# A hybrid encoder layer on 8 cores: the query weights' last chunk and the first expert gathers exchange places in SBUF

## The chip, the cores and the metric

The kernel runs on the 8 cores of one Trainium2 chip. Every core computes the output rows of 64 of the 512 tokens and exchanges nothing with the others while it runs. The metric is the device time of the slowest core in microseconds (us), as the median of several executions.

## The reference

One layer is computed: an embedding LayerNorm, a projection split among windowed attention and a Hyena branch of two long convolutions, a group norm and an output product with a second LayerNorm, and then PEER, a retrieval of single-neuron experts. The last part, which the change touches, is cut to this:

```python
q = (hf @ wq).reshape(T, PEER_HEADS, PEER_QDIM)          # 2048 x 2048 weights, 8 heads
s1 = q[..., :128] @ subkeys[0].T ; s2 = q[..., 128:] @ subkeys[1].T
v1, i1 = top_k(s1, 16) ; v2, i2 = top_k(s2, 16)
sc, ci = top_k(v1[..., :, None] + v2[..., None, :], 16)  # over 256 candidates
e = i1[ci // 16] * 128 + i2[ci % 16] ; g = softmax(sc)   # 128 experts for each token
a = einsum('tkd,td->tk', U[e], h)
out = einsum('tk,tkd->td', g * gelu(a), V[e])
h = layer_norm(alpha * h + out)
```

## The kernel before

The work of a core comes in stages: the filters' spectra, the projections and attention, the long convolutions (`LongConvs`), the output product (`Mixing`), the second norm (`SecondNorm`), and then routing and experts (`Routing`, `Experts`). All of them share one SBUF whose places are laid out by hand; `at["work"]`, `at["w_out"]`, `at["Y"]`, `at["v"]`, `at["x1"]` and others are byte offsets, and tiles of a later stage lie on tiles of an earlier one. Semaphores say when a place is free.

**The query weights.** `peer_wq` is 16.8 MB, cut into 16 pieces of 1 MB, numbered 0 to 15. Four pieces make a chunk, and chunk g gives the queries of heads 2g and 2g+1. TensorE multiplies by chunk 0 in `Routing.first_chunk` (weights split into a high part `wq_hi` and a low part `wq_lo`) and by chunks 1 to 3 in `Routing.chunk` (line 1623). At the end of each chunk the semaphore `routing.used` rises by one. Pieces 12 to 15 (chunk 3) load into `w_out`, where `wq_hi` stands until chunk 0 is used, so the SyncE queue (SP), which runs its list in order, holds them back until `used` is 1.

**Routing.** After chunk g, ScalarE copies the query rows out (line 1664), TensorE turns them and scores them, and VectorE picks (`Routing.pick`). `picks` holds 64 columns, 16 for each g; every row of the 128 partitions stands for one token and one half of the heads. For g = 0 the first 8 picks are handed out before the other 8. ScalarE works in a fixed order: `routing.scalar(1)` stands behind the weight of pair 0, `routing.scalar(2)` behind that of pair 3, and `routing.scalar(3)` behind that of pair 5.

**The gathers.** GpSimd (POOL) issues one indirect DMA for each pick column: 128 rows of 16 KB (an expert's row of U and of V together, a "pair"), 2.10 MB. There are 60 pairs, and then four columns in smaller parts. POOL issues them strictly in order (`gather_pair`), each after its place is free (`slot_free`). VectorE computes `dot(n)` (line 1890) on the landed pair n, ScalarE makes its weight (lines 1914 and 1917), and VectorE adds the weighted V row (`add(n)`, line 1940, which raises `summed`). There are 7 places of 32 KB a partition: `x1`, `work0`, `work1`, `work2`, `v`, `w_out0`, `w_out1`. `work1` and `work2` lie where chunk 1 stands, `v` where half of chunk 2 stands, and the two `w_out` places where chunk 3 stands. The order of use is in `slot`, and what a first use waits for is in `slot_free`:

```python
elif self.slot(n) >= len(self.early):
    pool.wait_ge(self.routing.used, 3 if self.slot(n) == len(self.early) else 4)
elif n >= 2:
    pool.wait_ge(self.routing.used, 2)
```

So pairs 0 to 7 run twice over `x1`, `work0`, `work1`, `work2`; pair 8 takes `v` when `used` is 3, pair 9 takes `w_out0` when `used` is 4, and from then on each place is used again every 7 pairs.

Of the kernel before, what the change touches and what calls it, by code (L numbers as in the profile page):

```python
# [27 lines left out]
P = 128  # L28
D = 2048
# [17 lines left out]
WB = 2 * HALF  # L47
# [11 lines left out]
KB = 1024  # L59


class Scope(ExitStack):
# [3 lines left out]
    def __init__(self, nc, at, prefix="", last=False):  # L66
        super().__init__()
        self.prefix, self.last = prefix, last
        self.nc, self.at, self.base = nc, int(at), -(-nc.sbuf_base // 64) * 64
# [1687 lines left out]
class Experts:  # L1757
# [11 lines left out]

    LATE = PAIRS - 4  # L1770

    def __init__(self, s, late, sums, small, early, later, last_u, acc, h1, routing, consts):
        self.early, self.later, self.last_u = early, later, last_u
        self.acc, self.h1, self.routing, self.consts = acc, h1, routing, consts
        self.X = late.sb("last_rows", [P, D // 2])
        self.gain = late.sb("norm2_gain", [P, D // 2])
        self.bias = late.sb("norm2_bias", [P, D // 2])
        self.out = sums.sb("expert_sums", [P, 2, D])
        self.dots = small.sb("expert_dots", [P, PICKS])
        self.weights = small.sb("expert_weights", [P, PICKS])  # L1780
        self.pair_weights = small.sb("expert_pair_weights", [P, len(self.ON_TENSOR), OWN])
        self.last_index = small.sb("last_pick_index", [P, 4])
        self.last_picks = small.sb("last_pick_rows", [P, 3, 4], U32)
        self.half_fold = small.sb("half_fold", [P, P])
        self.half_apart = small.sb("half_apart", [P, P])
        self.stats = small.sb("norm2_stats", [P, 2, 6])
        self.mv = small.sb("norm2_half_meanvar", [P, 2])
        self.both = small.sb("norm2_meanvar", [P, 3])
        self.std = small.sb("norm2_std", [P, 2])
        self.rstd = small.sb("norm2_rstd", [P, 1])  # L1790
        self.eps = small.sb("norm2_eps", [P, 1])
        self.landed = [s.sem(f"pair_landed{i}") for i in range(len(early) + len(later))]
        self.u_landed = [s.sem(f"last_u_landed{i}") for i in range(4)]
        self.v_landed = [s.sem(f"last_v_landed{i}") for i in range(3)]
        self.dotted = s.sem("dots_ready")
        self.gelued = s.sem("gelu_ready")
        self.weighted = s.sem("weights_ready")
        self.summed = s.sem("pairs_summed")
        self.begun = s.sem("sums_begun")
        self.quarters = s.sem("last_row_added")  # L1800
        self.pairs_ready = s.sem("pair_weights_ready")
        self.last_gelued = s.sem("last_gelu_ready")
        self.on_tensor = s.sem("rows_used_by_tensor")
        self.quarter_landed = [s.sem(f"last_row_landed{q}") for q in range(4)]
        self.last_split = s.sem("last_picks_ready")
        self.folded = s.sem("sums_folded")
        self.params_landed = s.sem("norm2_params_landed")
        self.halves_set = s.sem("norm2_halves_set")
        self.half_ready = s.sem("norm2_half_ready")
        self.both_ready = s.sem("norm2_both_ready")  # L1810
        self.var_ready = s.sem("norm2_var_ready")
        self.std_ready = s.sem("norm2_std_ready")
        self.gained = s.sem("norm2_gained")
        self.ready = s.sem("norm2_ready")

    def slot(self, n):

        n_early, n_late = len(self.early), len(self.later)
        if n < 2 * n_early:
            return n % n_early  # L1820
        return n_early + (n - 2 * n_early) % (n_early + n_late) if (n - 2 * n_early) % (n_early + n_late) < n_late \
            else (n - 2 * n_early) % (n_early + n_late) - n_late

    def place(self, n):
        at = self.slot(n)
        return self.early[at] if at < len(self.early) else self.later[at - len(self.early)]

    def uses(self, n):

# [2 lines left out]
    def slot_free(self, pool, n):  # L1832

        before = [m for m in range(n) if self.slot(m) == self.slot(n)]
        if before:
            pool.wait_ge(self.summed, before[-1] + 1)
        elif self.slot(n) >= len(self.early):
            pool.wait_ge(self.routing.used, 3 if self.slot(n) == len(self.early) else 4)
        elif n >= 2:
            pool.wait_ge(self.routing.used, 2)  # L1840

    def gather_pair(self, pool, a, n):
        self.slot_free(pool, n)
# [205 lines left out]
def mixing_and_experts_stage(nc, at, a, v_tok, x1_tok, x2, mixT, gain, attn_halves, consts, dft, G, dft_landed,  # L2049
# [3 lines left out]
    with Scope(nc, 0, last=True) as s, ExitStack() as scopes:  # L2053

        def place(name):
            return scopes.enter_context(Scope(nc, at[name]))

        acc = s.ps("mixing_acc", [P, 8, 512])
        idft = place("idft").sb("idft", [P, TT, T])
        Y = place("Y").sb("output_spectrum", [P, HY // UNIT, 2, 2, 2, UNIT])  # L2060
        convs = LongConvs(s, place("work"), dft, idft, G, Y, acc, v_tok, x1_tok, dft_landed, g_landed)

        rows_late = [place("w_out").sb("w_out_rows", [P, 4, D]), place("more_w_out").sb("more_w_out_rows", [P, 2, D])]
        w_out = [rows_late[0][:, k, :] for k in range(4)] + [rows_late[1][:, k, :] for k in range(2)]
# [4 lines left out]
        late = place("work")  # L2069
# [3 lines left out]
        h1 = late.sb("h1", [P, D])  # L2073
        late.at = at["work"] + 32 * KB
        spare = late.sb("wq_in_work", [P, D])
        x1 = place("G").sb("h1_centred", [OWN, D])
# [1 line left out]
        free.at = at["v"] - 5 * P  # L2078
        second = SecondNorm(s, mid, free, mixing, acc, x1, h1, hT, parts, consts)

        in_G, in_Y, in_w_out = (place(name).sb(f"wq_in_{name}", [P, n, WB])
                                for name, n in (("G", 2), ("Y", 4), ("w_out", 4)))
        wq = [in_Y[:, i, :] for i in range(4)]
        wq += [spare[:, :], w_out[4], w_out[5], w_out[7]]
        wq += [tile[:, i, :] for tile in (in_G, in_w_out) for i in range(tile.shape[1])]
        wq = [block.rearrange("p (x c) -> p x c", x=4) for block in wq]

        in_v = place("v").sb("wq_in_v", [P, 4, 2, 512])
# [4 lines left out]
        small = place("mixT")  # L2093
        routing = Routing(s, small, place("attn_halves"), acc, mixing, second, wq, in_Y, wq_hi, wq_lo, consts)

        early = [place("x1").sb("expert_pair_x1", [P, 2, D])]
        rows = place("work")
        rows.at = at["work"] + 16 * KB
        early += [rows.sb(f"expert_pair_work{i}", [P, 2, D])[:, :, :] for i in range(3)]
        later = [place("v").sb("expert_pair_v", [P, 2, D])]  # L2100
        ends = place("w_out")
        later += [ends.sb(f"expert_pair_w_out{i}", [P, 2, D]) for i in range(2)]
        last_u = [tile[:, x, :] for tile in (place("idft").sb("last_u_idft", [P, 2, D]), place("G").sb("last_u_G", [P, 2, D]))
                  for x in range(2)]
        sums = place("Y")
        sums.at = at["Y"] + 16 * KB
        experts = Experts(s, place("Y"), sums, small, early, later, last_u, acc, h1, routing, consts)
        chain = s.sem("late_chain")
        block = s.enter_context(nc.Block())

        @block.sync
        def _(sp):
            def load_w_out(*ks):
                for k in ks:
# [24 lines left out]
            load_w_out(7)
            load_wq(9)  # L2140

            sp.wait_ge(convs.multiplied, 2 * LongConvs.NP)
            load_wq(11)

            sp.wait_ge(mixing.back_ready, 2)
            load_wq(0, 1, 2, 3)
            routing.load(sp, a)

            sp.wait_ge(mixing.out_ready, 4)
            load_wq(5, 6, 7)  # L2150

            sp.wait_ge(second.turned, 4)
            load_wq(10)

            sp.wait_ge(routing.used, 1)
            load_wq(12, 13, 14, 15)

            sp.wait_ge(routing.used, Routing.NH)
            experts.load_params(sp, a)
            experts.store(sp, a["out"], stored)  # L2160
# [296 lines left out]
```

## Time and profile before

| | |
|---|---|
| median of 3 runs | 1006.06 us (1005.94 to 1008.04) |
| profiled execution | 1006.36 us |
| span of its slowest core (core 4) | 1004.8 us |
| spans of the 8 cores | 990.3 to 1004.8 us |
| busy over the span, core 4 | TensorE 60%, VectorE 69%, ScalarE 27%, GpSimd 23% |
| DMA of core 4 | 238.54 MB, of which 134.22 MB by indirect gathers |

The span goes from the first to the last instruction of a core; the profiled execution's own time is 1.56 us longer than that of core 4. "DMA share" in a row is the mean busy share of the core's 16 DMA engines, and GB/s is what they moved. An operation's idle time stands in brackets behind it with what released it.

### The profile page before, as it was taken

How to read it: one execution, taken by the hardware profiler on the slowest of the kernel's cores; microseconds unless marked ns; L12 is line 12 of the kernel's file. 1: busy time of each engine (PE TensorE's matmuls, PEld its weight loads, DVE VectorE, ACT ScalarE, POOL GpSimd, SP SyncE). 2: the span in 40 equal slices, each digit the busy share in tenths (PEclk: the TensorE clock that was granted, in tenths of full speed). 3: DMA queues.
4: the chain of work that ended last, by engine and by line, in shares of the span. 5: the costliest groups of instructions: out<-in, count | busy, mean ns of one | idle time of the engine just before them, and what ended most of it. 6: DMA issues, size and time to landing. Idle time of an engine off the chain costs nothing.

```text
span 1004.8 us, 9554 instructions; the slowest of 8 cores (990.3 to 1004.8 us)
## 1 busy us (share of the span) xinstructions
PE 598.1 (60%) x2702; PEld 449.0 (45%) x2702; DVE 689.8 (69%) x960; ACT 275.2 (27%) x503; POOL 235.9 (23%) x181
## 2 busy tenths in 40 slices
PE   5788878999999999999999987500000000000004
PEld 3577668888778777778863642100000000000001
DVE  5789845554544556559785646897789778977866
ACT  1577634533433444320013132110011001100000
POOL 2355540000000000037551011141114110515410
PEclk9999989999999999999999998855555555555556
DMA  8636355654435336558355489999999999999994
GB/s 215 150 134 183 125 156 191 201 167 160 134 126 168 116 105 199 198 199 295 126 197 207 154 290 334 327 343 344 339 351 350 345 343 344 347 338 351 347 339 159
DMA packets 40968, 238.54 MB, mean 237 GB/s; under 512 B 5449, under 2 KB 10889, under 8 KB 28628
## 3 DMA queue, kind: packets, MB, share of 16 engines
q0 software_dynamic: 9968, 134.22, 38.5%
q1 hardware_dynamic: 30948, 103.70, 32.1%
q8 instruction: 23, 0.38, 0.2%
q14 instruction: 29, 0.24, 0.1%
HBM read 227.95 MB, written 9.96 MB: 237 GB/s over the span
## 4 chain that ended last, share of the span: by engine, by line
DMA 31%; PE 11%; DVE 9%; issue 5%; ACT 1%; DVEq 0%; ACTq 0%; POOLq 0%
DMA expert_pair_work<-peer_uv,picks 14%; DMA expert_pair_w_out<-peer_uv,picks 7%; DMA expert_pair_x<-peer_uv,picks 6%; DMA expert_pair_v<-peer_uv,picks 3%; DVE expert_sums L1940 3%; PE mixing_acc L1413 2%; PE mixing_acc L1251 2%; PE mixing_acc L1262 2%; PE mixing_acc L1623 1%; DVE products L1290 1%; DVE imaginary_part L1288 1%; DVE mixing_acc L1276 1%; DVE mixing_acc L1277 1%; DVE mixing_acc L1289 1%; PE mixing_acc L1355 1%
## 5 line engine op out<-in xcount | busy, mean ns | idle before, releaser
L244 PE MATMUL mixing_acc<-ones_sb 128*128 128x128 f32 x60 | 8.7, 299 | 323.8 <-DVE expert_sums L1940 323.8
L244 PEld LDWEIGHTS mixing_acc<-ones_sb 128*128 128x128 f32 x60 | 8.1, 210 | 324.8 <-issue 324.6
L889 PE MATMUL in_acc<-h0T_split,in_w_split 128*128 128x512 f32 (+1 forms) x320 | 121.2, 379 | 8.0 <-DVE in_w_split L146 4.7
L146 DVE TENSOR_TENSOR in_w_split<-raw_weights,in_w_split 128x1024 fp32r<-128x1024 f32 x86 | 101.7, 1221 | 34.2 <-ACT in_w_split L140 34.0
L891 PE MATMUL in_acc<-h0T_split,in_w_split 128*128 128x512 f32 (+1 forms) x320 | 120.8, 378 | 0.0
L890 PE MATMUL in_acc<-h0T_split,in_w_split 128*128 128x512 f32 (+1 forms) x320 | 120.8, 377 | 0.0
L140 ACT ACTIVATE in_w_split<-raw_weights 128x1024 fp32r<-128x1024 f32 x88 | 89.0, 1052 | 29.6 <-DMA raw_weights<-w_in 27.2
L1309 POOL TENSOR_TENSOR products<-products,imaginary_part 128x512 f32<-128x512 f32 x15 | 19.1, 1274 | 320.3 <-DVE products L1290 320.3
L1890 DVE SCALAR_TENSOR_TENSOR expert_pair_work<-expert_pair_work,h 128x2048 f32<-128x2048 f32 x27 | 61.9, 2291 | 36.6 <-DMA expert_pair_work<-peer_uv,picks 36.6
L1914 ACT ACTIVATE expert_weights<-expert_dots 128x1 f32<-128x1 f32 x60 | 12.2, 203 | 272.2 <-DVE expert_pair_work L1890 126.9
L889 PEld LDWEIGHTS in_acc<-h0T_split,in_w_split 128*128 128x128 f32 x320 | 61.1, 191 | 21.1 <-issue 10.6
L520 PE MATMUL filter_spectrum_acc<-taps_sum_difference,filter_dft 128*128 128x256 f32 x256 | 62.7, 393 | 7.6 <-DVE spectrum_piece L620 7.6
L891 PEld LDWEIGHTS in_acc<-h0T_split,in_w_split 128*128 128x128 f32 x320 | 61.1, 191 | 10.2
L890 PEld LDWEIGHTS in_acc<-h0T_split,in_w_split 128*128 128x128 f32 x320 | 61.0, 191 | 10.2
L1848 POOL DMA_INDIRECT expert_pair_work<-peer_uv,picks x27 | 37.3, 1381 | 120.4 <-DVE expert_sums L1940 112.8
L1940 DVE SCALAR_TENSOR_TENSOR expert_sums<-expert_pair_work,expert_weights,expert_sums 128x2048 f32<-128x2048 f32 x27 | 63.4, 2348 | 0.8 <-ACT expert_weights L1917 0.8
L1031 DVE TENSOR_TENSOR edges<-edge_taps,in_acc 128x7 f32<-128x7 f32 x16 | 2.6, 162 | 87.0 <-ACT conv L1122 87.0
L1251 PE MATMUL mixing_acc<-v_tok,dft 128*128 128x256 f32 x256 | 56.1, 379 | 1.1 <-PEq L768 1.1
L520 PEld LDWEIGHTS filter_spectrum_acc<-taps_sum_difference,filter_dft 128*128 128x128 f32 x256 | 48.4, 195 | 17.5 <-issue 11.3
L1251 PEld LDWEIGHTS mixing_acc<-v_tok,dft 128*128 128x128 f32 x256 | 48.6, 190 | 7.9 <-issue 1.3
L1890 DVE SCALAR_TENSOR_TENSOR expert_pair_w_out<-expert_pair_w_out,h 128x2048 f32<-128x2048 f32 x16 | 36.7, 2293 | 17.3 <-DMA expert_pair_w_out<-peer_uv,picks 17.3
L1122 ACT ACTIVATE conv<-in_acc,tap_bias,taps 128x512 f32<-128x512 f32 x16 | 12.4, 777 | 100.3 <-PE in_acc L891 100.3
(326 smaller groups left out, 1329.1 us busy)
## 6 DMA issues: line engine op xcount, KB each, us to landing
raw_weights<-w_in SPq DMA_DIRECT2D x88, 512.0 KB, 5.7
spectra<-spectrum_piece SPq DMA_DIRECT2D x16, 512.0 KB, 3.1
filter_spectrum<-spectra SPq DMA_DIRECT2D x16, 512.0 KB, 4.8
h<-x SPq DMA_DIRECT2D x4, 1024.0 KB, 12.0
w_out_rows<-w_out SPq DMA_DIRECT2D x4, 1024.0 KB, 8.0
wq_in_Y<-peer_wq SPq DMA_DIRECT2D x4, 1024.0 KB, 10.5
wq_in_w_out<-peer_wq SPq DMA_DIRECT2D x4, 1024.0 KB, 11.6
w_pairs<-f_w SPq DMA_DIRECT2D x8, 256.0 KB, 7.5
```

Of the source, the lines that this page charges most:

```text
L140: act.activation(self.part(i, 0), self.raw[:, i % RAW, :], ACT.Copy).then_inc(self.hi_ready, 1)
L146: engine.tensor_tensor(self.part(i, 1), self.raw[:, i % RAW, :], self.part(i, 0).bitcast(F32), ALU.subtract).then_inc(self.lo_ready[i % 2], 1)
L520: mm = pe.matmul(piece_ps[:, i % 2, par, part * UNIT:(part + 1) * UNIT], dft[:, 2 * par + x, at:at + P], sums[:, u % 2, part, 2 * par + x, :],
L889: pe.matmul(out, hi, xs[:, 0, k, 0:cols], start=k == 0, stop=False)
L890: pe.matmul(out, hi, xs[:, 1, k, 0:cols], start=False, stop=False)
L891: mm = pe.matmul(out, lo, xs[:, 0, k, 0:cols], start=False, stop=k == KC - 1)
L1251: mm = pe.matmul(out[:, q, :], self.dft[:, 2 * par + x, part * 2 * P + j * P:part * 2 * P + (j + 1) * P], self.z_tok[:, 2 * par + x, self. ...
L1262: mm = pe.matmul(out[:, b, :], self.idft[:, f, b * P:(b + 1) * P], self.Y[:, c, f % 2, f // 2, b // 2, :], start=f == 0, stop=f == 3)
L1413: return pe.matmul(self.out(q), self.mix[:, k, :, :].rearrange("p h t -> p (h t)"), self.w[k][:, q * 512:(q + 1) * 512], start=False, stop ...
L1848: pool.indirect_dma_start(self.place(n).rearrange("p x c -> p (x c)"), None, a["peer_uv"], bass.IndirectOffsetOnAxis(self.routing.picks[:, ...
L1890: return dve.scalar_tensor_tensor(row, row, 1.0, self.h1[:, :], ALU.mult, ALU.mult, accum_out=self.dots[:, n:n + 1]).then_inc(self.dotted, 1)
L1940: dve.scalar_tensor_tensor(sums, self.place(n)[:, 1, :], self.weights[:, n:n + 1], sums, ALU.mult, ALU.add).then_inc(self.summed, 1)
```

## The change

Pieces 12 and 13 now go into `work`, 16 KB behind its start, where the convolutions' products stood. SP issues them behind the loads of chunk 0 and of the subkeys, once `convs.y_ready` is 16 (the last output spectrum is written). Pieces 14 and 15 go into `Y`, where `wq_lo` stands, and are issued when `used` is 1, as before. The 7 gather places are the same 7, but with other neighbours: `w_out0` and `w_out1` are now free when `used` is 1, `work0` only when `used` is 4, because pieces 12 and 13 stand in it. The order of the first uses is x1, w_out0, w_out1, work1, work2, v, then x1 again, then work0, and from there each place again every 7 pairs.

```diff
+    FREE_AFTER = (0, 1, 1, 2, 2, 3, 4)
...
     def slot(self, n):
-        n_early, n_late = len(self.early), len(self.later)
-        if n < 2 * n_early:
-            return n % n_early
-        return n_early + (n - 2 * n_early) % (n_early + n_late) if (n - 2 * n_early) % (n_early + n_late) < n_late \
-            else (n - 2 * n_early) % (n_early + n_late) - n_late
+        if n < 6:
+            return n
+        return {6: 0, 7: 6}[n] if n < 8 else self.slot(n - len(self.pairs))
...
         if before:
             pool.wait_ge(self.summed, before[-1] + 1)
-        elif self.slot(n) >= len(self.early):
-            pool.wait_ge(self.routing.used, 3 if self.slot(n) == len(self.early) else 4)
-        elif n >= 2:
-            pool.wait_ge(self.routing.used, 2)
+        elif n >= 1:
+            pool.wait_ge(self.routing.used, self.FREE_AFTER[self.slot(n)])
...
-        in_G, in_Y, in_w_out = (place(name).sb(f"wq_in_{name}", [P, n, WB])
-                                for name, n in (("G", 2), ("Y", 4), ("w_out", 4)))
+        in_G, in_Y, in_Y_end = (place(name).sb(f"wq_in_{label}", [P, n, WB])
+                                for name, label, n in (("G", "G", 2), ("Y", "Y", 4), ("Y", "Y_last", 2)))
+        work0 = place("work")
+        work0.at = at["work"] + 16 * KB
+        in_work0 = work0.sb("wq_in_work0", [P, 2, WB])
...
-        wq += [tile[:, i, :] for tile in (in_G, in_w_out) for i in range(tile.shape[1])]
+        wq += [tile[:, i, :] for tile in (in_G, in_work0, in_Y_end) for i in range(2)]
...
+        work_pairs = [rows.sb(f"expert_pair_work{i}", [P, 2, D]) for i in range(3)]
+        v_pair = place("v").sb("expert_pair_v", [P, 2, D])
+        pairs = [x1_pair, *w_out_pairs, *work_pairs[1:], v_pair, work_pairs[0]]
...
             load_wq(0, 1, 2, 3)
             routing.load(sp, a)
+            sp.wait_ge(convs.y_ready, 2 * LongConvs.NP)
+            load_wq(12, 13)
+
             sp.wait_ge(mixing.out_ready, 4)
             load_wq(5, 6, 7)
...
             sp.wait_ge(routing.used, 1)
-            load_wq(12, 13, 14, 15)
+            load_wq(14, 15)
```

Two places show the order. The first is POOL's list of gathers from pair 0 on (the names end in a buffer's number). Before:

```order
110 L1848 DMA expert_pair_x1_4128<-peer_uv,picks_4122 128x4096
111 L1848 DMA expert_pair_work0_4129<-peer_uv,picks_4122 128x4096
112 L1848 DMA expert_pair_work1_4130<-peer_uv,picks_4122 128x4096
113 L1848 DMA expert_pair_work2_4131<-peer_uv,picks_4122 128x4096
114 L1848 DMA expert_pair_x1_4128<-peer_uv,picks_4122 128x4096
115 L1848 DMA expert_pair_work0_4129<-peer_uv,picks_4122 128x4096
116 L1848 DMA expert_pair_work1_4130<-peer_uv,picks_4122 128x4096
117 L1848 DMA expert_pair_work2_4131<-peer_uv,picks_4122 128x4096
118 L1848 DMA expert_pair_v_4132<-peer_uv,picks_4122 128x4096
119 L1848 DMA expert_pair_w_out0_4133<-peer_uv,picks_4122 128x4096
```

The same place of POOL's list in the changed kernel:

```order
110 L1845 DMA expert_pair_x1_4129<-peer_uv,picks_4123 128x4096
111 L1845 DMA expert_pair_w_out0_4130<-peer_uv,picks_4123 128x4096
112 L1845 DMA expert_pair_w_out1_4131<-peer_uv,picks_4123 128x4096
113 L1845 DMA expert_pair_work1_4133<-peer_uv,picks_4123 128x4096
114 L1845 DMA expert_pair_work2_4134<-peer_uv,picks_4123 128x4096
115 L1845 DMA expert_pair_v_4135<-peer_uv,picks_4123 128x4096
116 L1845 DMA expert_pair_x1_4129<-peer_uv,picks_4123 128x4096
117 L1845 DMA expert_pair_work0_4132<-peer_uv,picks_4123 128x4096
```

The place that waits for `used` 3 (`v`) moved from the ninth gather to the sixth, and the first that waits for `used` 4 from the tenth (`w_out0`) to the eighth (`work0`).

The second is SP's list, from chunk 0's loads (`wq_in_Y`) to the last piece. Before, where `wq_in_w_out` is pieces 12 to 15:

```order
74 L2119 DMA wq_in_Y<-peer_wq 128x2048 x4
75 L1589 DMA subkeysT<-subkeysT 128x2x128
76 L1590 DMA iota_4126<-iota 128x16
77 L2119 DMA more_w_out_rows<-peer_wq 128x2048 x2
78 L2119 DMA w_out_rows_dft<-peer_wq 128x2048
79 L2119 DMA wq_in_G<-peer_wq 128x2048
80 L2119 DMA wq_in_w_out<-peer_wq 128x2048 x4
```

In the changed kernel, where `wq_in_work` is pieces 12 and 13 and `wq_in_Y_last` is 14 and 15:

```order
74 L2120 DMA wq_in_Y<-peer_wq 128x2048 x4
75 L1589 DMA subkeysT<-subkeysT 128x2x128
76 L1590 DMA iota_4127<-iota 128x16
77 L2120 DMA wq_in_work_4106<-peer_wq 128x2048 x2
78 L2120 DMA more_w_out_rows<-peer_wq 128x2048 x2
79 L2120 DMA w_out_rows_dft<-peer_wq 128x2048
80 L2120 DMA wq_in_G<-peer_wq 128x2048
81 L2120 DMA wq_in_Y_last<-peer_wq 128x2048 x2
```

Two of the four loads moved ahead, behind `iota` and in front of chunk 1's.

## Rows read from the trace of the kernel before

**Rows 1.** The page, busy tenths of the DMA engines in 40 slices.
```profile
DMA  8636355654435336558355489999999999999994
```

**Rows 2.** Spans and mean granted TensorE clock of two cores.
```profile
core 4: 1004.8 us, clock 0.815
core 5: 995.7 us, clock 0.819
```

**Rows 3.** Windows of core 4: busy of each engine, granted clock, DMA share, GB/s.
```profile
549.00:566.00 17.00, 15.47 (x47) 7.85 (x48) 10.81 (x10) 2.34 (x3) 0.20 (x1) 1.00 0.01 1
...
581.00:592.00 11.00, 11.00 (x64) 6.84 (x63) 6.85 (x33) 6.87 (x8) 0.00 (x0) 1.00 0.98 333
592.00:594.00 2.00, 2.00 (x6) 0.63 (x5) 1.58 (x8) 0.00 (x0) 1.67 (x2) 1.00 0.58 246
594.00:596.00 2.00, 2.00 (x6) 0.69 (x5) 1.47 (x9) 0.21 (x1) 0.39 (x1) 1.00 0.69 176
596.00:600.00 4.00, 4.00 (x10) 1.10 (x8) 0.65 (x3) 1.47 (x3) 0.00 (x0) 1.00 1.03 373
600.00:610.00 10.00, 2.10 (x14) 1.64 (x14) 3.40 (x3) 2.65 (x5) 1.87 (x2) 0.74 0.98 324
610.00:620.00 10.00, 10.00 (x22) 3.06 (x21) 6.80 (x6) 1.38 (x5) 0.94 (x1) 0.92 0.99 342
620.00:630.00 10.00, 8.32 (x30) 3.00 (x29) 8.39 (x7) 2.06 (x6) 3.70 (x2) 1.00 0.97 329
630.00:640.00 10.00, 10.00 (x25) 3.17 (x24) 6.96 (x7) 0.80 (x4) 1.87 (x2) 1.00 1.00 338
...
700.00:800.00 100.00, 0.00 (x0) 0.00 (x0) 83.67 (x89) 11.41 (x38) 21.84 (x16) 0.50 0.99 346
...
980.00:990.00 10.00, 5.91 (x17) 2.15 (x18) 9.61 (x6) 1.98 (x4) 0.00 (x0) 0.50 0.85 334
```

**Rows 4.** Timeline of SP's DMA issues, core 4.
```profile
537.87 0.52 SPq L1590 DMA_DIRECT2D iota<-iota  x1
...
579.51 2.43 SPq L2119 DMA_DIRECT2D wq_in_w_out<-peer_wq  x4
```

**Rows 5.** Timeline of POOL's gathers, core 4 (pairs 0, 2, 3, 8, 9).
```profile
592.02 1.11 POOL L1848 DMA_INDIRECT expert_pair_x<-peer_uv,picks  x1 [42.83 <-DVE picks L1746]
...
601.03 0.94 POOL L1848 DMA_INDIRECT expert_pair_work<-peer_uv,picks  x1 [6.65 <-PE mixing_acc L1623]
602.28 0.94 POOL L1848 DMA_INDIRECT expert_pair_work<-peer_uv,picks  x1 [0.30 <-issue]
...
633.99 0.94 POOL L1848 DMA_INDIRECT expert_pair_v<-peer_uv,picks  x1 [0.30 <-issue]
641.77 0.94 POOL L1848 DMA_INDIRECT expert_pair_w_out<-peer_uv,picks  x1 [6.85 <-PE mixing_acc L1623]
```

**Rows 6.** Timeline of TensorE, core 4: chunk 2 (two rows) and chunk 3.
```profile
609.69 7.98 PE L1623 MATMUL mixing_acc<-wq_in_v,h_turned 128*64 128x512 f32 x16
617.50 7.03 PE L1623 MATMUL mixing_acc<-wq_in_G,h_turned 128*64 128x512 f32 x16
...
627.10 13.90 PE L1623 MATMUL mixing_acc<-wq_in_w_out,h_turned 128*64 128x512 f32 x32
```

**Rows 7.** Timeline of VectorE (DVE), core 4: the dots of pairs 0 and 3.
```profile
602.59 2.29 DVE L1890 SCALAR_TENSOR_TENSOR expert_pair_x<-expert_pair_x,h 128x2048 f32<-128x2048 f32 x1 [4.50 <-DMA expert_pair_x<-peer_uv,picks]
...
621.66 2.29 DVE L1890 SCALAR_TENSOR_TENSOR expert_pair_work<-expert_pair_work,h 128x2048 f32<-128x2048 f32 x1 [0.43 <-DMA expert_pair_work<-peer_uv,picks]
```

**Rows 8.** Timeline of ScalarE, core 4: pair 3's weight, chunk 2's rows.
```profile
624.35 0.30 ACT L1917 ACTIVATE expert_weights<-expert_weights,gates 128x1 f32<-128x1 f32 x1
624.69 0.59 ACT L1664 ACTIVATE query_rows<-mixing_acc 64x512 f32<-64x512 f32 x1
```

**Rows 9.** Windows of core 5, columns as in rows 3.
```profile
592.00:596.00 4.00, 4.00 (x10) 1.10 (x8) 0.46 (x3) 1.27 (x3) 0.00 (x0) 1.00 1.03 422
```

**Rows 10.** Timeline of TensorE, core 3: chunk 3.
```profile
624.50 15.15 PE L1623 MATMUL mixing_acc<-wq_in_w_out,h_turned 128*64 128x512 f32 x32
```

More of the change, by code:

```diff
@@ L1770, with __init__ @@
     LATE = PAIRS - 4
-    def __init__(self, s, late, sums, small, early, later, last_u, acc, h1, routing, consts):
-        self.early, self.later, self.last_u = early, later, last_u
+    FREE_AFTER = (0, 1, 1, 2, 2, 3, 4)
+    def __init__(self, s, late, sums, small, pairs, last_u, acc, h1, routing, consts):
+        self.pairs, self.last_u = pairs, last_u
         self.acc, self.h1, self.routing, self.consts = acc, h1, routing, consts
@@ L1791, in __init__ @@
         self.eps = small.sb("norm2_eps", [P, 1])
-        self.landed = [s.sem(f"pair_landed{i}") for i in range(len(early) + len(later))]
+        self.landed = [s.sem(f"pair_landed{i}") for i in range(len(pairs))]
         self.u_landed = [s.sem(f"last_u_landed{i}") for i in range(4)]
@@ L1816, in slot @@
     def slot(self, n):
-        n_early, n_late = len(self.early), len(self.later)
-        if n < 2 * n_early:
-            return n % n_early
-        return n_early + (n - 2 * n_early) % (n_early + n_late) if (n - 2 * n_early) % (n_early + n_late) < n_late \
-            else (n - 2 * n_early) % (n_early + n_late) - n_late
+        if n < 6:
+            return n
+        return {6: 0, 7: 6}[n] if n < 8 else self.slot(n - len(self.pairs))
     def place(self, n):
-        at = self.slot(n)
-        return self.early[at] if at < len(self.early) else self.later[at - len(self.early)]
+        return self.pairs[self.slot(n)]
     def uses(self, n):
@@ L2094, in mixing_and_experts_stage @@
         routing = Routing(s, small, place("attn_halves"), acc, mixing, second, wq, in_Y, wq_hi, wq_lo, consts)
-        early = [place("x1").sb("expert_pair_x1", [P, 2, D])]
+        x1_pair = place("x1").sb("expert_pair_x1", [P, 2, D])
+        ends = place("w_out")
+        w_out_pairs = [ends.sb(f"expert_pair_w_out{i}", [P, 2, D]) for i in range(2)]
         rows = place("work")
         rows.at = at["work"] + 16 * KB
[L2099 to L2102, printed above, removed]
+        work_pairs = [rows.sb(f"expert_pair_work{i}", [P, 2, D]) for i in range(3)]
+        v_pair = place("v").sb("expert_pair_v", [P, 2, D])
+        pairs = [x1_pair, *w_out_pairs, *work_pairs[1:], v_pair, work_pairs[0]]
         last_u = [tile[:, x, :] for tile in (place("idft").sb("last_u_idft", [P, 2, D]), place("G").sb("last_u_G", [P, 2, D]))
@@ L2106, in mixing_and_experts_stage @@
         sums.at = at["Y"] + 16 * KB
-        experts = Experts(s, place("Y"), sums, small, early, later, last_u, acc, h1, routing, consts)
+        experts = Experts(s, place("Y"), sums, small, pairs, last_u, acc, h1, routing, consts)
         chain = s.sem("late_chain")
```

## The prediction, made before the changed kernel was run

> **What bounds the kernel now.** I began with the spans: core 4 is the slowest, 9.1 us behind core 5 [rows 2], so everything is worked out on core 4. Then the page's line of DMA shares: from the 25th slice (603 us) to the last but one the DMA engines are busy nine tenths or more [rows 1]. The windows say it closer: 0.97 to 1.03 in every window from 596 to 800, at 324 to 373 GB/s, 346 in the long run [rows 3]. VectorE has room there (84 busy us in 100). So from 596 on the end is set by bytes: 134.22 MB of gathers at about 346 GB/s. A microsecond in which the DMA engines stand still after 596 is a microsecond at the end; one before it, as in 549 to 566, where they move nothing [rows 3], costs nothing unless an engine waits. The reader should see in the rows of POOL what feeds them: a queue that runs ahead of the data. The tenth gather is issued at 641.77, when chunk 3 is used [rows 5], while the windows around it show no gap [rows 3].
>
> **Pieces 12 and 13 go early.** They are issued behind `iota`, at about 538.4 [rows 4], behind chunk 0's four pieces in the same queue. y_ready is no wait: the last back-transform needed it before chunk 0's loads. 2.1 MB at 333 GB/s, the rate of 581 to 592 [rows 3], are 6.3 us, and they run in 549 to 566, which is empty. SP's next order waits for the output product anyhow. Cost 0; were that hole not there, chunk 1's pieces would land up to 6.3 us later.
>
> **What they leave free.** Before, four pieces are issued at 579.51 [rows 4]. The windows 581 to 592 and 592 to 594 hold 3.66 + 0.49 = 4.15 MB, which is those four pieces (4.19 MB) and nothing else [rows 3]. Now two of them are through by about 587.5. But the first gather is issued at 592.02, released by the picks [rows 5], and its bytes flow from 594: 2.0 us after the issue. So the 6.3 us that are saved become idle time of the DMA engines. What of this can be a gain? The old pieces' tail ends where the gather begins, so nothing, or at most the tail's overlap; I take 0 and keep 2.0 us as the upper end of a gain (the tail had held the first gather by all of its 2.0 us).
>
> The third gather no longer waits for chunk 1, and goes at about 594.7 instead of 601.03. It is worth nothing: two pairs, 4.19 MB, keep the engines busy until about 607, and the share is 0.98 or more already [rows 3].
>
> **The wait that takes its place.** This is the term. A pair is 2.097 MB. POOL issues in order. Before, nine pairs (18.9 MB) stand ahead of the first gather that needs `used` 4; now seven (14.7 MB). Data of core 4 from 594 on [rows 3]: 0.35 + 1.49 = 1.84 MB by 600, and 3.24, 3.42, 3.29, 3.38 MB in the next four windows, 15.17 MB by 640. Seven pairs are through at 640 - 0.49/0.338 = 638.55.
> When is `used` 4? Chunk 3 runs from 627.10 for 13.90, to 641.00, with no DMA in the way, and POOL issued on it at 641.77 [rows 5, 6]. Its start hangs on chunk 2's end (624.53) [rows 6] and on ScalarE, which copies chunk 2's rows at 624.69, right behind pair 3's weight [rows 8], whose dot began at 621.66 [rows 7]. Pair 3 is still the fourth gather and is still issued at about 601, so it lands when it did. Chunk 2's start hangs in the same way on pair 0, the same gather as before. So the eighth gather goes at 641.77, and its bytes flow 2.0 us later, at 643.75. Gap: 643.75 - 638.55 = 5.2 us.
> A start is also slow: the first 2 us moved 176 GB/s instead of some 346 [rows 3], which loses 1.0 us. Together 6.2 us.
> Queued behind the eighth gather are gathers 9 to 12, whose places have been free for long; VectorE waits for their pairs.
>
> **The sixth gather** (`v`, `used` 3) is a smaller case: issued at 624.53 + 0.77 = 625.3, flowing at 627.3, while five pairs (10.49 MB) are through at 620 + 1.99/0.329 = 626.0. A gap of 1.3 us and a slow start of 1.0; then pairs 5 and 6 need 12.4 us, to 640.7. That is still before 643.75, so it lies inside the gap counted above and adds 0. Without that cover it would cost 2.3.
>
> **What comes back.** Core 5 moved 422 GB/s [rows 9] in a window in which core 4 was just beginning; so partners don't have 346 each as a fixed lot. At its very end core 4 moved 334 GB/s at a share of 0.85, 393 for a full share, against 346 [rows 3]. What is pushed into that stretch costs 346/393 = 0.88. Of 6.2 us that returns up to 0.7 if core 5 is less late than core 4, nothing if both are equally late. I take 0.4.
>
> The Trainium skill, HBM Reference, Specifications (TRN2), says that two cores share the bandwidth of their HBM domain and that one that streams alone gets well above its share. The rows on core 5 agree (422 against 346). By that rule alone, if the gap of core 4 fell wholly on streaming of core 5 and the other way round, about half of the 6.2 us would come back, and the time would be near 1009.2.
>
> For the start of a gather the row gives 2.0 us from issue to first bytes [rows 3, 5]. The Trainium skill, DMA: Bandwidth & Descriptors, Latency and other measured facts, gives a first byte after about 1 us for DMAs issued by GpSimd. By that page the sum would be an estimated 1.0 us less.
>
> **Sum.** 6.2 - 0.4 = 5.8 us on the profiled execution: 1006.36 + 5.8 = 1012.2. The median is 0.3 us below the profiled execution, so 1011.9; I say 1012. About 0.2% (2 us) is what a measurement of this kernel can tell from no change.
>
> **The rivals.**
> (a) The queue runs dry, as above. Lower end: no slow start, first bytes after 1.0 us (half of the 2.0 seen), 0.7 back: 3.5 us, 1009.6. Upper end: with five gathers in the queue instead of four, pair 3 lands later, and its dot lets chunk 3 begin up to 2 us later: 1014.2. Chance 0.70.
> (b) The gap is larger, because TensorE's clock falls. Core 3's chunk 3 took 15.15 us instead of 13.90 [rows 6, 10], and the clock of core 4 was at the lower level (granted 0.50) for whole stretches whenever TensorE stood idle [rows 3]. If TensorE waits longer ahead of chunk 3, all of it may run at 1.2 instead of 2.4 GHz: 13.9 us more at worst, 1026; a part of it, 1015 to 1020. Against it: TensorE's wait there is short, and full clock is shown in 620 to 640. Chance 0.12.
> (c) No change, within 2 us: the cores' gaps fall at different times (9 us between cores 4 and 5) and partners give the bandwidth to each other, and the end catches up nearly all. For it speaks the 422 GB/s; against it that all cores have the same gap, and that core 4 is behind. 1006 to 1008. Chance 0.10.
> (d) Faster: the old tail of pieces 14 and 15 did hold the first gather, which now flows 2.0 us sooner, and pair 0's landing brings chunk 2 and 3 forward as well. 1006.06 - 2.0 = 1004.1. It decides only if chunk 3 is also used before seven pairs are through, that is 5.2 us sooner than now relative to them. Nothing in the rows of TensorE says so. Chance 0.08.
>
> **The numbers.** Slower 0.82 (a and b), same 0.10, faster 0.08. The range from 1007 to 1017 holds (a), most of (c)'s upper half and the lower part of (b), and leaves out (d) and (b)'s top. The likeliest case's own range is 1009.6 to 1014.2.
>
> **What would show it.** In the trace after, on core 4: pieces 12 and 13 moving between 549 and 556, and the DMA engines idle from about 588 to 594; the third gather at about 594.7; the eighth, into `work0`, waiting for TensorE's L1623 and issued near 641.8, with a hole in the DMA share from about 638.5 to 644; chunk 2 and 3 at their old times; all later gathers 5 to 6 us later. Wrong would be: a share near 1.0 through 635 to 645, or `used` 4 ahead of the seventh pair's last bytes; or a first gather whose dot begins at 600 instead of 602.6.

## The result and the profile after

The changed kernel takes 1014.55 us in the median of three executions (1014.30 to 1014.69), beside 1006.59 us for the kernel before on the same chip: a ratio of 1.0076, 95% interval 1.0059 to 1.0093. It is slower by 8 us; 5.8 were forecast. In a fourth execution (1048.20 us) some cores were granted a lower clock; the times of such executions are left out here and below, and where a profile has such cores only the stretch, defined below, is read from it, which they leave alone (in `s8` 408.6 and 414.5 us on two such cores, 409.0 to 414.9 on the other six).

A correction to the words on the kernel before: a gather place is 16 KB a partition (4096 floats), not 32. The rest of that section is unaffected.

The slowest core of the profiled execution is now core 3. Its span and that of two others:

```profile
core 0: 1008.4 us, clock 0.816
core 3: 1013.0 us, clock 0.812
core 4: 998.9 us, clock 0.818
```

Which core is slowest differs from execution to execution, as the cores reach their first gather at different moments (583.5 to 592.0 us before, 584.5 to 594.9 after). So beside the time I use a second measure that doesn't hold this spread: **the stretch**, a core's span less the start of its first gather. Before, it is 406.8 to 412.8 us, 409.6 in the mean of the 8 cores; after, 414.4 to 420.5, mean 416.6. That is 7.0 us of the 8.0.

The loads of SP on core 3 after, in order of time (start, duration). They answer to [rows 4].

```profile
538.25 0.55 SPq L1590 DMA_DIRECT2D iota<-iota  x1
538.90 1.31 SPq L2120 DMA_DIRECT2D wq_in_work<-peer_wq  x2
...
580.02 0.80 SPq L2120 DMA_DIRECT2D wq_in_Y_last<-peer_wq  x2
```

Pieces 12 and 13 are the `wq_in_work` row, issued at 538.90. POOL's gathers on core 3 after, pairs 0 to 8, to be read against [rows 5]:

```profile
592.54 1.11 POOL L1845 DMA_INDIRECT expert_pair_x<-peer_uv,picks  x1 [42.83 <-DVE picks L1746]
593.92 0.94 POOL L1845 DMA_INDIRECT expert_pair_w_out<-peer_uv,picks  x1 [0.27 <-issue]
595.13 0.94 POOL L1845 DMA_INDIRECT expert_pair_w_out<-peer_uv,picks  x1 [0.27 <-issue]
601.55 0.94 POOL L1845 DMA_INDIRECT expert_pair_work<-peer_uv,picks  x1 [5.48 <-PE mixing_acc L1623]
602.76 0.94 POOL L1845 DMA_INDIRECT expert_pair_work<-peer_uv,picks  x1 [0.27 <-issue]
627.72 1.69 POOL L1845 DMA_INDIRECT expert_pair_v<-peer_uv,picks  x1 [24.02 <-PE mixing_acc L1623]
629.68 2.00 POOL L1845 DMA_INDIRECT expert_pair_x<-peer_uv,picks  x1 [0.27 <-issue]
645.87 0.94 POOL L1845 DMA_INDIRECT expert_pair_work<-peer_uv,picks  x1 [14.19 <-PE mixing_acc L1623]
647.07 0.93 POOL L1845 DMA_INDIRECT expert_pair_w_out<-peer_uv,picks  x1 [0.27 <-issue]
```

The brackets say it: 24.02 us and then 14.19 us in which POOL stood behind a wait for TensorE's line 1623, the end of chunk 2 and of chunk 3. The windows of core 3 show what the DMA engines did meanwhile (columns as in [rows 3]; the last two are DMA share and GB/s):

```profile
549.00:566.00 17.00, 15.44 (x45) 7.33 (x44) 11.14 (x10) 2.81 (x3) 0.71 (x1) 1.00 0.35 142
581.00:592.00 11.00, 11.00 (x66) 7.16 (x66) 6.44 (x32) 6.87 (x8) 0.00 (x0) 1.00 0.52 191
592.00:594.00 2.00, 2.00 (x6) 0.69 (x5) 1.56 (x7) 0.00 (x0) 1.19 (x2) 1.00 0.00 0
594.00:596.00 2.00, 2.00 (x6) 0.65 (x5) 1.58 (x6) 0.00 (x0) 1.73 (x2) 1.00 0.41 115
...
610.00:620.00 10.00, 10.00 (x25) 3.34 (x22) 8.18 (x6) 1.38 (x5) 0.00 (x0) 0.72 0.98 340
620.00:630.00 10.00, 8.33 (x30) 3.21 (x29) 8.72 (x7) 1.47 (x4) 2.01 (x2) 0.96 0.55 234
630.00:635.00 5.00, 5.00 (x9) 1.38 (x8) 0.88 (x1) 0.77 (x3) 1.68 (x1) 0.73 0.75 262
635.00:640.00 5.00, 5.00 (x13) 1.64 (x12) 2.20 (x1) 0.00 (x0) 0.00 (x0) 1.00 1.02 436
640.00:645.00 5.00, 5.00 (x12) 1.37 (x10) 4.69 (x18) 0.50 (x2) 0.00 (x0) 1.00 0.36 141
645.00:650.00 5.00, 0.09 (x1) 0.00 (x0) 3.82 (x17) 0.00 (x0) 3.32 (x4) 0.98 0.74 196
...
700.00:800.00 100.00, 0.00 (x0) 0.00 (x0) 83.05 (x87) 10.92 (x36) 22.57 (x17) 0.50 0.99 346
```

Where [rows 3] had 329 to 338 GB/s from 620 to 640, there are two holes now, one ahead of the sixth gather's bytes and one ahead of the eighth's. 142 GB/s x 17 us = 2.4 MB now move where next to nothing moved before; the two pieces are 2.1 MB of them. The engines stand still ahead of the first gather (0 in 592 to 594). From 700 on the rate is what it was, 346: nothing is caught up.

TensorE's chunks 2 and 3 on core 3 after, which release those two gathers:

```profile
610.48 9.60 PE L1623 MATMUL mixing_acc<-wq_in_v,h_turned 128*64 128x512 f32 x16
619.91 7.03 PE L1623 MATMUL mixing_acc<-wq_in_G,h_turned 128*64 128x512 f32 x16
...
629.70 8.53 PE L1623 MATMUL mixing_acc<-wq_in_work,h_turned 128*64 128x512 f32 x16
638.06 7.03 PE L1623 MATMUL mixing_acc<-wq_in_Y_last,h_turned 128*64 128x512 f32 x16
```

The end follows the eighth gather. Over the 8 cores of this kernel it goes 47.5 to 53.3 us behind the first (49.6 in the mean), and the stretch less that time is 365.9 to 367.9 us on every one of them.

### The profile page after: what moved, and what is told of

Its sections match the earlier page's. It is cut to its first block, busy times and chain, and to the rows that moved or that the text cites. A ratio compares the mean times of both kernels' runs of the same rounds, so it can differ in the third digit from the quotient of the medians.

```text
span 1013.0 us, 9556 instructions; the slowest of 8 cores (998.9 to 1013.0 us)
## 1 busy us (share of the span) xinstructions
PE 600.5 (59%) x2702; PEld 450.1 (44%) x2702; DVE 689.2 (68%) x960; ACT 274.8 (27%) x503; POOL 227.4 (22%) x181
## 4 chain that ended last, share of the span: by engine, by line
DMA 30%; PE 13%; DVE 9%; issue 4%; ACT 1%; DVEq 0%; ACTq 0%; POOLq 0%
DMA expert_pair_work<-peer_uv,picks 15%; DMA expert_pair_v<-peer_uv,picks 6%; DMA expert_pair_w_out<-peer_uv,picks 6%; DMA expert_pair_x<-peer_uv,picks 4%; PE mixing_acc L1623 3%; DVE expert_sums L1937 2%; PE mixing_acc L1413 2%; PE mixing_acc L1251 2%; PE mixing_acc L1262 2%; DVE products L1290 1%; DVE imaginary_part L1288 1%; DVE mixing_acc L1276 1%; DVE mixing_acc L1277 1%; DVE mixing_acc L1289 1%; PE mixing_acc L1355 1%
## 5 line engine op out<-in xcount | busy, mean ns | idle before, releaser
L1887 DVE SCALAR_TENSOR_TENSOR expert_pair_work<-expert_pair_work,h 128x2048 f32<-128x2048 f32 x25 | 57.3, 2291 | 28.7 <-DMA expert_pair_work<-peer_uv,picks 28.7
L1887 DVE SCALAR_TENSOR_TENSOR expert_pair_w_out<-expert_pair_w_out,h 128x2048 f32<-128x2048 f32 x18 | 41.2, 2291 | 25.8 <-DMA expert_pair_w_out<-peer_uv,picks 25.8
L1937 DVE SCALAR_TENSOR_TENSOR expert_sums<-expert_pair_work,expert_weights,expert_sums 128x2048 f32<-128x2048 f32 x25 | 58.7, 2348 | 0.1
L1845 POOL DMA_INDIRECT expert_pair_work<-peer_uv,picks x25 | 33.2, 1327 | 111.1 <-DVE expert_sums L1937 87.8
L1937 DVE SCALAR_TENSOR_TENSOR expert_sums<-expert_pair_w_out,expert_weights,expert_sums 128x2048 f32<-128x2048 f32 x18 | 42.3, 2348 | 0.0
## 6 DMA issues: line engine op xcount, KB each, us to landing
wq_in_Y<-peer_wq SPq DMA_DIRECT2D x4, 1024.0 KB, 10.8
```

The source lines that it names most:

```text
L1845: pool.indirect_dma_start(self.place(n).rearrange("p x c -> p (x c)"), None, a["peer_uv"], bass.IndirectOffsetOnAxis(self.routing.picks[:, ...
L1887: return dve.scalar_tensor_tensor(row, row, 1.0, self.h1[:, :], ALU.mult, ALU.mult, accum_out=self.dots[:, n:n + 1]).then_inc(self.dotted, 1)
L1937: dve.scalar_tensor_tensor(sums, self.place(n)[:, 1, :], self.weights[:, n:n + 1], sums, ALU.mult, ALU.add).then_inc(self.summed, 1)
```

## The experiments

Theory A: seven pairs stand ahead of the gather that waits for chunk 3, nine did before, and the DMA engines run dry until chunk 3 is used; from the first gather on, bytes set the end. Theory B: it is the moved loads, by the hole ahead of the first gather or by what they disturb. All results stand in one table behind the edits. "MB" are the bytes that a core moved from 2 us behind its first gather on (so with next to nothing of the tail of pieces 12 to 15), summed from windows, mean of the 8 cores; the stretch is as above.

**1. Only the waits, in the kernel before** (`b_waits`).

```diff
     def gather_pair(self, pool, a, n):
         self.slot_free(pool, n)
+        if n in (5, 7):
+            pool.wait_ge(self.routing.used, 3 if n == 5 else 4)
```

> The kernel before, with its loads and places, and two waits added in the gathers: the sixth waits until chunk 2 is used, the eighth until chunk 3 is. Theory A (the DMA queue runs dry behind the eighth gather, nothing else of the change costs): the median goes from 1006.6 to 1012 to 1015 us, the DMA share falls below 0.8 for some microseconds about 50 us after the first gather. Theory B (the moved loads cost: the DMA engines stand still ahead of the first gather, or pieces 12 and 13 disturb the output product): 1006 to 1008, since the loads are those of before.

The stretch is 416.6 us in the mean, to the tenth that of the changed kernel, and the time 1012.84 us in the one execution that counts, against 1003.26 to 1007.43 in five of the kernel before on that chip. On core 3 of this kernel the hole is in the same place. POOL (pairs 5 to 7):

```profile
624.77 2.26 POOL L1850 DMA_INDIRECT expert_pair_work<-peer_uv,picks  x1 [10.99 <-PE mixing_acc L1623]
627.30 2.00 POOL L1850 DMA_INDIRECT expert_pair_work<-peer_uv,picks  x1 [0.27 <-issue]
641.39 0.93 POOL L1850 DMA_INDIRECT expert_pair_work<-peer_uv,picks  x1 [12.08 <-PE mixing_acc L1623]
```

and the window of the wait's end:

```profile
640.00:644.00 4.00, 0.61 (x2) 0.00 (x0) 3.13 (x18) 0.00 (x0) 2.08 (x3) 0.83 0.49 81
```

So theory B falls: with the old loads and the old places, two waits alone make the loss of the stretch.

**2. How many pairs stand ahead** (`s8`, `s9`, `s9v`). The changed kernel, with only the order of its places changed (0 is x1, 1 and 2 w_out, 3 and 4 work1 and work2, 5 v, 6 work0):

```diff
-        if n < 6:
-            return n
-        return {6: 0, 7: 6}[n] if n < 8 else self.slot(n - len(self.pairs))
+        first = (0, 1, 2, 3, 4, 5, 0, 1, 6)        # s8
+        first = (0, 1, 2, 3, 4, 5, 0, 1, 2, 6)     # s9
+        first = (0, 1, 2, 3, 4, 0, 1, 5, 2, 6)     # s9v
+        return first[n] if n < len(first) else self.slot(n - len(self.pairs))
```

> The changed kernel with its loads, but w_out0 is used a second time ahead of work0, so that eight pairs stand ahead of the gather that waits for chunk 3. Theory A: one pair more is 6.1 us more cover; of the 8.0 us lost 5 to 6 come back at once, 1008 to 1010 us. Theory B: 1014.6, as the changed kernel.

> As before it, with w_out1 used twice too: nine pairs ahead of the gather that waits for chunk 3, as in the kernel before, while v (waits for chunk 2) stays the sixth. Theory A: the gap at the eighth is gone, the gap at the sixth (estimated 2.3 us, 1.3 of standing still and 1.0 of a slow start) has no cover any more: 1007.5 to 1009.5 us. Theory B: 1014.6.

> Nine pairs ahead of the gather that waits for chunk 3, and v is the eighth gather instead of the sixth (x1 and w_out0 are used again first). Theory A: no gap is left, 1005.5 to 1007.5 us; if the old tail of pieces 14 and 15 did hold the first gather, it lies up to 2 us under the kernel before, 1004.6. Theory B: 1014.6.

All three ran on the chip of `b_waits`, and the times of `s8` and `s9v` are one execution each. With eight pairs ahead the stretch is 412.0 us, with nine and `v` still sixth 412.0 as well, with nine and `v` eighth 409.6, that of the kernel before to the tenth. So the eighth pair all but closes the gap at chunk 3 (on core 2 of `s8` some 2 us at 135 to 139 GB/s are left of it), the ninth adds nothing to the mean, and what is left (2.4 us, where 2.3 were estimated) is the wait of the sixth gather for chunk 2, which has no cover any more. The times of `s9` (1011.58 and 1014.83) miss the 1007.5 to 1009.5 expected. In the first of the two its cores began to gather at 585.4 to 595.8, 3.6 us later in the mean than those of the kernel before, which the stretch leaves out; for the second no trace shows it.

The measured time of `s9v` needed repeats on other chips:

> The changed kernel with nine pairs ahead of chunk 3 and v eighth, a second time, beside the version with the norm's rows early and on the same chip. Theory A: the same time as the kernel before within 1.5 us, the stretch from first gather to end 409 to 410.5 us.

> The changed kernel with nine pairs ahead of chunk 3 and v eighth, a third time, for its ratio to the kernel before. Theory A: 0.998 to 1.002, the stretch from first gather to end 409 to 410.5 us in the mean of the cores.

They gave stretches of 409.8 and 409.7 us, and the third, with 8 executions against 13, a ratio of 1.0007 (0.9995 to 1.0019). In its trace the hole ahead of the first gather is there as in the changed kernel, and costs nothing. Core 2 of that run, windows:

```profile
592.00:594.00 2.00, 2.00 (x6) 0.56 (x5) 1.65 (x7) 0.00 (x0) 1.11 (x1) 1.00 0.00 0
594.00:600.00 6.00, 6.00 (x15) 1.92 (x14) 2.74 (x13) 1.68 (x3) 1.89 (x2) 1.00 0.69 243
...
620.00:630.00 10.00, 8.17 (x30) 3.00 (x29) 6.42 (x5) 1.86 (x5) 2.82 (x3) 1.00 1.00 338
630.00:640.00 10.00, 10.00 (x25) 3.15 (x23) 7.81 (x8) 0.99 (x4) 0.00 (x0) 1.00 0.99 342
640.00:650.00 10.00, 2.45 (x6) 0.55 (x4) 8.09 (x36) 0.00 (x0) 2.82 (x3) 0.89 1.00 329
```

No hole from 620 to 650, though `work0` waited for chunk 3 until 643.23.

**3. Chunk 3's use moved later and sooner** (`after_clock`, `after_clock26`). In `Routing.tensor` of the changed kernel, behind chunk 1:

```diff
+            if g == 1:
+                keep_clock(pe, acc[:, 1, :], self.consts["ones"], 60)   # or 26
             pe.wait_ge(self.kept, g + 1)
```

> The changed kernel, with 60 small products of ones (some 6 us) behind chunk 1, where TensorE otherwise waits 7 us for pair 0 and its clock falls to the lower level. They write a bank that nothing reads. Theory A (the end follows the moment at which chunk 3 is used, and chunk 2 and 3 run slower where the clock fell): chunk 2 and 3 take 7.0 us for every 16 products on every core, the eighth gather goes 47 to 48 us behind the first on all cores (now 47.5 to 53.3), and the stretch from a core's first gather to its end, 416.6 us in the mean of the cores, is 1.5 to 3 us shorter, 3 to 5 us on the slowest. Theory B (the clock plays no part; the gap is set by pair 3's landing alone): the eighth gather stays at 47.5 to 53.3 and the stretch at 416.6.

The expectation missed, by my sizing: 60 products took 13.7 us, not 6, and held chunk 2 back. TensorE on core 4 (each product is two rows of work, x120):

```profile
593.16 13.66 PE L244 MATMUL mixing_acc<-ones_sb 128*128 128x128 f32 x120
608.35 7.03 PE L1623 MATMUL mixing_acc<-wq_in_v,h_turned 128*64 128x512 f32 x16
```

It is a test all the same. Behind it chunk 2 took 7.03 us for every 16 products on all cores (chunk 3's first 16 still took 8.73 on five), the sixth gather went 38.0 us behind the first on every core, the eighth at 55.6 in the mean instead of 49.6, and the stretch grew from 416.6 to 423.7: 7.1 us for 6.0. It ran on another chip, where the kernel before took 1011.1 us; the ratio there, 1.0098 (1.0061 to 1.0135), does not tell it from the changed kernel's 1.0076 (1.0059 to 1.0093).

> The changed kernel with 26 small products of ones behind chunk 1 instead of the 60, which took 13.7 us and held chunk 2 back; by that measure 26 take 5.9 us and fit into TensorE's wait for pair 0 (7 us). Theory A: chunk 2 begins when it did in the changed kernel, chunk 2 takes 7.0 us for every 16 products on every core, the eighth gather goes 47 to 49.5 us behind the first instead of 47.5 to 53.3, and the stretch from a core's first gather to its end is 415 to 416 us in the mean instead of 416.6, with the longest core at 417 or less instead of 420.5. Theory B (the clock plays no part): 416.6 and 420.5.

With 26 the products took 6.07 us and fitted. The stretch is 414.9 us in the mean and 416.1 at most (416.6 and 420.5 without), the eighth gather at 49.2 us. The clock still fell on some cores; core 3 of this run, chunk 2's first half behind the products:

```profile
602.10 6.07 PE L244 MATMUL mixing_acc<-ones_sb 128*128 128x128 f32 x52
610.84 8.73 PE L1623 MATMUL mixing_acc<-wq_in_v,h_turned 128*64 128x512 f32 x16
```

So "7.0 us on every core" did not hold, nor did the eighth gather at 47 to 49.5 on all cores (46.9 to 51.8). The stretch came out about as expected, but most of the gain is not shown to be the clock's: the eighth gather goes 0.4 us sooner in the mean and 1.5 on the latest core, while the stretch is 1.7 and 4.4 us shorter. It ran on a third chip, without the changed kernel beside it. No time is read from this run.

**4. Using the hole** (`s9v_params`, `params_clock`). `s9v`, with piece 14 in the place `idft`, piece 15 and the norm's rows side by side in `Y`, and this order of SP (the edits of the places are left out):

```diff
-            load_wq(14, 15)
-
-            sp.wait_ge(routing.used, Routing.NH)
+            load_wq(15)
             experts.load_params(sp, a)
+
+            sp.wait_ge(second.rows_ready, 4)
+            load_wq(14)
```

> The changed kernel with the order of places that left no gap (nine pairs ahead of chunk 3, v eighth), and what stands idle ahead of the first gather put to use: the gain and bias rows of the last norm (1.05 MB), which load when chunk 3 is used, in the midst of the gathers, load when chunk 0 is used; piece 14 goes to the place of the inverse transform's table and of the turned rows and waits for their last use; piece 15 and the norm's rows share Y. Theory A (from the first gather on the end is set by bytes): 1.05 MB less at 343 GB/s, the stretch from first gather to end is 2 to 3 us shorter than the 409.6 us of the kernel before, its median 1003 to 1004.5 us. Rival: the rows are small and slip in between, or delay the first gather: 409.6 and 1006 to 1008.

> The version with the norm's rows early, a second time, on the chip of the one without. If the 1.05 MB that no longer fall among the gathers are the whole of its gain, its stretch from first gather to end is 2 to 3 us shorter than that of the version without, and its time 2 to 3 us shorter. If it is 1 us or less, the rest of the 3 us that it gained came from ahead of the first gather or from the chip's spread.

The loads of SP in the first of these, core 3, where the norm's rows now stand ahead of the gathers (in the kernel before they are issued at 641.07 on core 4, when chunk 3 is used):

```profile
583.37 1.12 SPq L1982 DMA_DIRECT2D norm_gain<-ln_g  x2
584.53 2.25 SPq L1982 DMA_DIRECT2D norm_bias<-ln_b  x2
589.95 0.33 SPq L2122 DMA_DIRECT2D wq_in_idft<-peer_wq  x1
```

The ratio to the kernel before is 0.9962 (0.9940 to 0.9984): 1006.0 us in the median of 10 executions, 1011.1 for the kernel before on that chip. The expected 1003 to 1004.5 us missed, on a chip where the kernel before is longer too; as a ratio to 1006.6 us it was 0.9964 to 0.9979. The stretch is 408.5 us there and 405.9 in the repeat, where `s9v` beside it has 409.8: 3.9 us less, a little more than the 3.1 us that 1.05 MB take at 343 GB/s. Why the first run shows only 1.1 us in the stretch stays open: by 150 us behind the first gather its cores had moved 0.58 MB less than in the repeat (1.7 of the 2.6 us between them), and it ran on the chip on which the kernel before took 1011.1 us, whose stretch no trace shows.

> The version with the norm's rows early, and the 26 small products behind chunk 1 that bring the use of chunk 3 forward. Theory A: with nine pairs ahead of it the use of chunk 3 is on no path, so the products change nothing: the stretch is 406 to 408.5 us with them as without, and the time 0.995 to 0.997 of the kernel before. If the use of chunk 3 still counts, the stretch is 0.5 to 1.5 us shorter than the 405.9 and 408.5 us of the two runs without.

406.1 us and a ratio of 0.9962 (0.9942 to 0.9981): with the products the kernel is like the repeat without them (405.9) and has the same ratio. Since the two runs without lie 2.6 us apart, and each ratio is good to some 2 us, an effect of 1 us would not be seen. What speaks for it that the use of chunk 3 is on no path here is the queue: from 44 to 62 us behind the first gather each core of both runs without the products moved 6.1 to 6.3 MB, some 340 to 348 GB/s, and no hole stands in it.

| kernel | pairs ahead of chunk 3 / chunk 2 | stretch us, mean (min to max) | MB after 50, 150 us | ratio or time |
|---|---|---|---|---|
| before | 9 / 8 | 409.6 (406.8 to 412.8) | 16.34, 50.52 | 1006.59 us |
| changed | 7 / 5 | 416.6 (414.4 to 420.5) | 14.70, 48.55 | 1.0076 |
| `b_waits` | 7 / 5 | 416.6 (414.6 to 420.4) | 14.68, 48.39 | 1012.84 us (before 1005.21) |
| `s8` | 8 / 5 | 412.0 (408.6 to 414.9) | 15.74, 50.01 | 1008.01 us (before 1005.21) |
| `s9` | 9 / 5 | 412.0 (408.3 to 414.7) | 15.69, 49.93 | 1011.58, 1014.83 us (before 1005.21) |
| `s9v` | 9 / 7 | 409.6 (407.2 to 411.8) | 16.46, 50.68 | 1006.02 us (before 1005.21) |
| `s9v_3` | 9 / 7 | 409.7 (407.0 to 412.9) | 16.40, 50.64 | 1.0007 |
| `after_clock` | 7 / 5 | 423.7 (421.7 to 424.4) | 13.81, 46.20 | 1.0098 |
| `after_clock26` | 7 / 5 | 414.9 (412.8 to 416.1) | 14.74, 48.75 | none |
| `s9v_params` | 9 / 7 | 408.5 (407.6 to 410.3) | 16.20, 50.55 | 0.9962 |
| `s9v_params_2` | 9 / 7 | 405.9 (403.8 to 408.2) | 16.62, 51.11 | none |
| `params_clock` | 9 / 7 | 406.1 (404.0 to 408.4) | 16.49, 50.95 | 0.9962 |

Seven pairs of 2.097 MB are 14.68 MB. Core 3 of the changed kernel moved 306 GB/s x 48 us = 14.69 MB by 50 us, 3.3 us ahead of its eighth gather: it has moved everything it was allowed to, and waits.

```profile
594.54:642.54 48.00, 38.17 (x98) 13.10 (x97) 27.40 (x30) 8.45 (x22) 6.83 (x6) 0.86 0.84 306
```

## Why the prediction came out as it did

**What bounds the kernel.** Right: the bytes missing by 150 us, at 346 GB/s (and with 1.05 MB less to move in the last three kernels of the table), give the stretch of every kernel to within 2 us.

**Pieces 12 and 13 go early at no cost.** Right. They moved in the empty stretch. From SP's issue of `iota` to the first gather it took 54.7 us in the mean of the cores before and 54.8 after, and `s9v_3`, with the moved loads, has the time of before within its interval (at most 1.9 us more).

**What they leave free is idle time.** Right for the end. Pair 0's dot begins 10.8 us behind its gather on core 3 (603.38), 10.6 on core 4 before [rows 5, 7]. Four cores, in each pair of neighbours (0 and 1, 2 and 3, and so on) the one that gathers first, do see it sooner: at 8.2 to 8.4 us, where their like had 9.1 to 9.7 before. The end gains nothing by it. Rival (d), faster by 2 us, is out.

**The gap ahead of the eighth gather.** The mechanism is shown by `b_waits` and by `s8`. Its size was forecast at 6.2 us with the slow start, from core 4; see below for the other cores.

**The sixth gather's gap.** 2.3 us was its estimate, if uncovered, and 2.4 is what `s8` and `s9` show. In the changed kernel it is covered by the larger one, as said: `s8` took 4.6 us of the 7.0 away, and moving `v` too the other 2.4, so with the larger gap closed it comes to light.

**What comes back: 0.4 us.** Wrong. Partners do lend bandwidth. Core 3, and then core 2 beside it, at the moment of core 2's first hole:

```profile
618.00:624.00 6.00, 6.00 (x15) 1.92 (x14) 4.99 (x6) 0.63 (x3) 0.00 (x0) 1.00 0.99 423
618.00:623.00 5.00, 3.17 (x18) 1.36 (x17) 3.83 (x3) 1.75 (x5) 3.22 (x2) 1.00 0.04 13
```

But what the loan brought was the fifth to the seventh pair, sooner, and behind them the queue was empty until chunk 3 was used. A faster engine reached the same wall earlier. Nor did the end give any back: the mean core is 6.7 us behind at 375 us (2.33 MB) and 7.0 at its end. This term is 0 in place of 0.4. The 1009.2 us that the prediction set beside it did not come either, and its "about half" was a wrong sum besides: at 422 against 346 GB/s a partner's hole of 6.2 us lends 1.4 us, not 3.1. The Trainium skill's statement on shared bandwidth (HBM Reference, Specifications (TRN2)), that a core which streams alone gets well above its share, agrees with the 423 here; the loan needs gathers in the queue.

**The size, 8.0 instead of 5.8.** Two inputs of the gap were taken from core 4, and other cores have others.

The first is the moment of chunk 3's use, 49.75 us behind the first gather. Over the cores of the changed kernel the eighth gather goes at 49.6 in the mean, as forecast, but on core 3, the slowest, at 53.3, since chunk 2's first half took 9.60 us and chunk 3's 8.53, where the granted clock was 0.72 to 0.77 in the windows around, a mean of the levels of 1.2 and 2.4 GHz. On all cores chunk 2's first half is slow (7.98 to 9.60 us); core 3 is the only one on which both come together. It had a chunk 3 of 15.15 us before too [rows 10], and nine pairs hid it: rival (b) was not a second case but a part of (a).

The second is the cover, seven pairs through at 638.55, 46.5 us behind the first gather. Core 4 is the last of the eight there. These rows of the kernel before, core 4 and core 5, hold 15.17 and 14.78 MB, of which 0.41 and 0.04 MB were left of pieces 12 to 15:

```profile
592.02:638.55 46.53, 36.96 (x103) 12.84 (x102) 27.89 (x35) 8.56 (x22) 10.44 (x9) 0.93 0.96 326
587.82:631.82 44.00, 35.78 (x99) 12.33 (x98) 27.52 (x35) 8.57 (x22) 9.62 (x9) 0.92 0.96 336
```

Counted so, seven pairs are through 44.0 to 46.5 us behind the first gather, 45.1 in the mean. The prediction's own sum, 2.0 us to the first bytes and 1.0 for the slow start, then gives 49.6 + 2.0 - 45.1 + 1.0 = 7.5 us for the mean core, where 7.0 was measured, and 55.6 + 2.0 - 45.1 + 1.0 = 13.5 for `after_clock`, where it was 14.1. For core 3 (46.0 and 53.3) it gives 10.3, where its stretch grew by 8.0; what made up the rest there is open. So in the mean the forecast was short by the cover, and on the slowest core by the use of chunk 3 as well; and since core 3's own inputs overshoot by 2.3 us, it is in part luck that 5.8 came as near to 8.0.

What I can't place: by 150 us the bytes behind make 5.7 us (1.97 MB), by 375 us 6.7; from 150 to 375 us the changed kernel's cores moved 344.0 GB/s in the mean, and those of the kernel before 345.8, but those of `b_waits` 345.6 at the same loss. The last 1.0 us, from 7.0 to 8.0, lies ahead of the first gather, where executions differ by more than that.

Rival (c), no change, failed for the reason above; the cores' gaps did fall apart in time, and the end is 8 us later all the same.

## What to carry to other kernels

When a transfer queue is the bound, count the transfers that may be issued ahead of each wait, and set their bytes against the time at which the wait ends; earlier permission for the first ones is worth nothing if a later one in the same order waits longer. Where places are handed out in order, use the free ones twice before the first use of a place that comes free late. A hole in a queue ahead of its bound stretch is worth filling with what would otherwise load inside that stretch, as the 0.9962 of `s9v_params` shows. And a cover that is counted on one core is that core's: where the slowest core decides, look for the core with the shortest cover and for the one with the latest wait.

## What the runs showed of the hardware

The first gather of the changed kernel, issued into an idle queue, showed its first bytes 1.5 us after its start on the four cores that gathered first of two neighbours, and 2.5 to 3.0 us after it on the other four (read in half microseconds); the eighth, also into an empty queue, within 2 us. Core 3, from its issue at 592.54 on:

```profile
592.54:595.54 3.00, 3.00 (x9) 0.95 (x8) 2.38 (x11) 0.00 (x0) 2.46 (x3) 1.00 0.00 0
595.54:596.54 1.00, 1.00 (x4) 0.34 (x3) 0.68 (x6) 0.23 (x1) 0.53 (x1) 1.00 0.92 262
```

The Trainium skill (DMA: Bandwidth & Descriptors, Latency and other measured facts) gives about 1 us to the first byte of a DMA that GpSimd issues; the first gathers here took longer, and the measurement decides. A core whose partner stood still moved 423 GB/s, against 346 when both gathered. And a product of 128x128 ones in f32 took 0.228 us at full clock (13.66 us for 60), twice what I had sized it at.
